# SwiGLU gate and up projections as 2x2 block products: seven products in place of eight, with bf16 weight sums held in DRAM, on eight cores

**Trace summary.** One profiled execution on the slowest core, in us unless ns is written; L12 is line 12 of the kernel. 1 busy time (PEld: TensorE's weight loads), 2 busy tenths in 40 slices (PEclk: granted clock), 3 DMA queues, 4 the chain that ended last, 5 costly groups with the idle time before them and its releaser, 6 DMA issues.

```text
span 3294.8 us, 47824 instructions; the slowest of 8 cores (3291.7 to 3294.8 us)
## 1 busy us (share of the span) xinstructions
PE 3132.8 (95%) x17008; PEld 1497.0 (45%) x17008; DVE 1295.1 (39%) x2588; ACT 1155.4 (35%) x1912; POOL 388.0 (12%) x726
## 2 busy tenths in 40 slices
PE   2999989999999999999999999999999999999989
PEld 1444434444444444444444444444444444444434
DVE  3234534552344523434324552345424343243331
ACT  2133333432326323274233331435223452235520
POOL 1110111011100111001110011101111011110010
PEclk9999989999999999999999999999999999999989
DMA  7896776899875998757986998778986869966587
GB/s 137 138 145 116 128 129 105 169 151 151 140 132 117 149 152 139 129 107 129 154 145 117 173 165 145 131 137 155 161 145 118 158 110 161 147 109 128 87 134 141
DMA packets 122772, 451.72 MB, mean 137 GB/s; under 512 B 13744, under 2 KB 14768, under 8 KB 122416
## 3 DMA queue, kind: packets, MB, share of 16 engines
q0 software_dynamic: 103824, 414.82, 75.8%
q1 hardware_dynamic: 18720, 33.85, 3.4%
HBM read 846.62 MB, written 16.78 MB: 262 GB/s over the span
## 4 chain that ended last, share of the span: by engine, by line
PE 89%; DVE 4%; ACT 3%; issue 2%; DMA 2%; SPq 0%; DVEq 0%; ACTq 0%
PE bank L469 18%; PE bank L483 17%; PE bank L473 17%; PE bank L504 10%; PE bank L547 3%; PE bank L576 3%; PE bank L563 3%; PE bank L551 3%; PE bank L516 3%; PE bank L388 2%; PE bank L568 2%; ACT actT L735 2%; PE bank L537 1%; DMA xres<-x 1%; PE bank L398 1%
## 5 line engine op out<-in xcount | busy, mean ns | idle before, releaser
L1057 POOL DMA_DIRECT2D ring<-ws x720 | 380.3, 531 | 2880.5 <-PE bank L473 1185.1
L469 PE MATMUL bank<-hT,ring 128*128 128x512 bf16 x2816 | 688.4, 388 | 19.3 <-DVE hT L805 7.6
L473 PE MATMUL bank<-hT,ring 128*128 128x512 bf16 x2816 | 668.6, 380 | 0.0
L483 PE MATMUL bank<-actT,ring 128*128 128x512 bf16 x2816 | 615.4, 379 | 0.0
L916 DVE TENSOR_TENSOR actT<-sg,bank 128x512 bf16<-128x512 f32 x352 | 241.7, 687 | 917.5 <-PE bank L473 701.4
L469 PEld LDWEIGHTS bank<-hT,ring 128*128 128x128 bf16 x2816 | 278.6, 100 | 372.3 <-issue 64.0
L735 ACT ACTIVATE actT<-bank,negM 128x512 bf16<-128x512 f32 (+3 forms) x640 | 351.9, 627 | 267.3 <-PE bank L516 231.4
L717 ACT ACTIVATE sg<-bank 128x512 f32<-128x512 f32 x352 | 207.6, 597 | 656.2 <-PE bank L469 652.9
L473 PEld LDWEIGHTS bank<-hT,ring 128*128 128x128 bf16 x2816 | 276.7, 98 | 336.1 <-issue 7.5
L483 PEld LDWEIGHTS bank<-actT,ring 128*128 128x128 bf16 x2816 | 274.7, 98 | 331.2 <-issue 5.6
L504 PE MATMUL bank<-hT,ring 128*128 128x512 bf16 x1536 | 361.6, 378 | 0.3 <-DMA ring<-ws 0.2
(11 more groups left out here) (111 smaller groups left out, 2299.5 us busy)
## 6 DMA issues: line engine op xcount, KB each, us to landing
ring<-ws POOLq DMA_DIRECT2D x352, 512.0 KB, 7.3
ring<-ws POOLq DMA_DIRECT2D x128, 704.0 KB, 9.0
ring<-ws POOLq DMA_DIRECT2D x64, 896.0 KB, 9.9
ring<-ws POOLq DMA_DIRECT2D x64, 768.0 KB, 9.4
ring<-ws POOLq DMA_DIRECT2D x104, 256.0 KB, 10.7
xres<-x SPq DMA_DIRECT2D x64, 256.0 KB, 7.7
out<-xres SPq DMA_DIRECT2D x64, 256.0 KB, 8.4
uqkv<-ws POOLq DMA_DIRECT2D x1, 1088.0 KB, 32.2
```

What stands on the lines that cost most here:

```text
L469: m = e.matmul(pg[:], lhsT=wv[:, 0, k, :], rhs=hT[:, k, :], start=(k == 0), stop=(k == 7))
L473: m = e.matmul(pu[:], lhsT=wv[:, 1, k, :], rhs=hT[:, k, :], start=(k == 0), stop=(k == 7))
L483: m = e.matmul(pd[:], lhsT=wv[:, k, :], rhs=actT[:, k, :], start=(k == 0), stop=(k == NFC - 1))
L1057: e.dma_start(out=ring[:, ring_off[i]:ring_off[i] + n], in_=ws_d[:, o:o + n]).then_inc(s_w[i % NWS], 16)
```

**Starting point.**

| what | value |
|---|---|
| times, us | 3303.09, 3551.16, 3636.41 (median 3551.16) |
| profiled execution | 3296.38 us; span of the slowest core 3294.8 us |
| TensorE busy | 3132.8 us, 95% of the span |
| VectorE / ScalarE / GpSimd busy | 39% / 35% / 12% |
| chain that ended last | TensorE 89%, VectorE 4%, ScalarE 3%, DMA 2% |
| gate (L469) and up (L473) matmuls | 2816 + 2816, 688.4 + 668.6 us busy |
| down matmuls (L483) | 2816, 615.4 us busy |
| granted TensorE clock, mean | 0.988 of full speed |

**Reference program.**

```python
def swiglu(h, w_gate, w_up, w_down):
    return (jax.nn.silu(h @ w_gate) * (h @ w_up)) @ w_down
# D_MODEL = 1024, D_FF = 2816, 16 x 2048 tokens, float32
x = x + 0.5 * swiglu(rmsnorm(x, ffn1_norm), ffn1_w_gate, ffn1_w_up, ffn1_w_down)
... # h = rmsnorm(x); latent attention + gated short convolution; x = x + merged @ w_out
x = x + 0.5 * swiglu(rmsnorm(x, ffn2_norm), ffn2_w_gate, ffn2_w_up, ffn2_w_down)
```

**Change tried.** The gate and up weights of two chunks form a 2x2 block matrix (128-feature chunk by half of the 1024 inputs), and the 512 tokens with the two input halves form another (`hA` blocks of 4 x 256). A *cell* of two chunks then takes seven products with sums of blocks (Winograd's form of Strassen's product), each of 2 x 4 matmuls with 256 columns, in place of 32 matmuls with 512 columns; three of the products are accumulated onto banks that hold an earlier one. VectorE puts the products together (`U2`, `U3`, `C22`, `C21`, `C12`), ScalarE applies silu by blocks, and the sums of the input blocks are made once a stage (`hsum`). The sums of the weight blocks are made by VectorE in token groups 0 and 1 and stored with the plain blocks as bf16 in DRAM (`cells_d`), from which the later groups load them: 17 of 22 cells in those two groups of each SwiGLU are still made in the plain way, and 71 of 88 cells of each SwiGLU in the new one. The ring shrinks from 14,336 to 9,600 elements, weights come in smaller pieces, and `hT` of the SwiGLU stages (`hA`) and of the mixer (`hB`) have one buffer each. The side work of the next stage is spread over other places.

```diff
+RING = 9600
+NCELL = NFC // 2
+HALF = G // 2
...
+CELL_PIECES = ((4, 1), (0, 2), (2, 1), (5, 2), (3, 1))
+
+PRODUCTS = ((1, 0, 0, 0, 0), (6, 1, 1, 0, 4), (7, 2, 1, 1, 5), (5, 3, 2, 0, 1), (2, 0, 3, 0, 2), (4, 2, 3, 1, 6), (3, 3, 4, 0, 3))
...
+    cells_d = {f: nc.dram_tensor("cells_" + f, [NCELL, 128, 7, 2, 512], BF16, kind="Internal").ap() for f in ("f1", "f2")}
...
-    hTb = [sb(f"hT{i}", [128, 8, G], BF16) for i in range(2)]
+    hA = sb("hA", [128, 7, 4, HALF], BF16)
+    hB = sb("hB", [128, 8, G], BF16)
...
+    P1c, U2, U3 = (cell[:, 512 * i:512 * i + 512] for i in range(3))
+    Cb = cell[:, 1536:3072].rearrange("p (j a n) -> p j a n", j=3, a=2)
+    s11 = cell[:, 3072:3328]
+    sg = [P1c, U2]
+    wsum = [cell[:, 1024 + 1024 * a:2048 + 1024 * a].bitcast(BF16).rearrange("p (j n) -> p j n", j=4) for a in range(2)]
...
+    def cells_of(st):
+        g = stages[st][1]
+        fast = {0: [], 1: list(range(5))}.get(g, list(range(NCELL)))
+        plain = {0: list(range(NCELL)), 1: list(range(5, NCELL))}.get(g, [])
+        return [(i, False) for i in plain] + [(i, True) for i in fast]
+    def stores_cell(st, i):
+        return i < 5 if stages[st][1] == 0 else stages[st][1] == 1 and i >= 5
...
+        def plain_chunk(st, f, c):
+            i, wt = weights(f"{f}gu{c}")
+            wv = wt.rearrange("p (a k m) -> p a k m", a=2, k=8)
+            for a, ended_by in enumerate(((act, "sg", st, c), (vec, "act", st, c))):
+                pb = bank(2 * (c % 2) + a, *ended_by)[:].rearrange("p (t n) -> p t n", t=2)
                 for k in range(8):
                     w.wait_ge(*vec.of("hT", st, k))
-                    m = e.matmul(pg[:], lhsT=wv[:, 0, k, :], rhs=hT[:, k, :], start=(k == 0), stop=(k == 7))
-                m.then_inc(*mm.up("gate", st, c))
-                pu = bank(2 * (c % 2) + 1, vec, "act", st, c)
-                for k in range(8):
-                    m = e.matmul(pu[:], lhsT=wv[:, 1, k, :], rhs=hT[:, k, :], start=(k == 0), stop=(k == 7))
-                m.then_inc(*mm.up("up", st, c))
-                piece_end(i)
-                side(sc, c)
+                    m = e.matmul(pb, lhsT=wv[:, a, k, :], rhs=hA[:, 2 * (k // 4):2 * (k // 4) + 2, k % 4, :],
+                                 start=(k == 0), stop=(k == 7))
+                m.then_inc(*mm.up(("gate", "up")[a], st, c))
+            piece_end(i)
+
+        def fast_cell(st, f, i, b0, sc, j):
+            ended_by = ((vec, "m11", st, i), (vec, "U2", st, i), (vec, "C21", st, i), (vec, "C12", st, i))
+            between = {2: (act, "P1c"), 4: (vec, "U3"), 3: (vec, "C22")}
+            open_piece = None
+            for p, b, q, at, block in PRODUCTS:
+                if open_piece is None or open_piece[0] != q:
+                    open_piece = (q,) + weights(f"{f}s{i}_{q}")
+                wv = open_piece[2].rearrange("p (j a k m) -> p j a k m", a=2, k=4, m=128)
+                if p in between:
+                    w.wait_ge(*between[p][0].of(between[p][1], st, i))
+                else:
+                    bank(b0 + b, *ended_by[b])
+                for k in range(4 * (block in (2, 3)), 4 * (block in (2, 3)) + 4):
+                    w.wait_ge(*vec.of("hT", st, k))
+                if block in (1, 4, 5, 6):
+                    w.wait_ge(*vec.of("T", st, block))
+                for a in range(2):
+                    for k in range(4):
+                        m = e.matmul(banks[b0 + b][:, a * HALF:(a + 1) * HALF], lhsT=wv[:, at, a, k, :], rhs=hA[:, block, k, :],
+                                     start=(p not in between and a == 0 and k == 0), stop=(k == 3), skip_group_check=True)
+                m.then_inc(*mm.up("P%d" % p, st, i))
+                if at == CELL_PIECES[q][1] - 1:
+                    piece_end(open_piece[1])
+                if p == 5:
+                    side(sc, 2 * j)
+
+        def ffn(st, f, sc):
+            own_banks = st + 1 < NST and stages[st + 1][0] == "mx"
+            for j, (i, fast) in enumerate(cells_of(st)):
+                if fast:
+                    fast_cell(st, f, i, 0 if own_banks else 4 * (j % 2), sc, j)
+                else:
+                    plain_chunk(st, f, 2 * i)
+                    side(sc, 2 * j)
+                    plain_chunk(st, f, 2 * i + 1)
+                side(sc, 2 * j + 1)
...
+                for h in range(2):
+                    i, wt = weights(f"{f}d{c}_{h}")
+                    wv = wt.rearrange("p (k m) -> p k m", k=11)
+                    for k in range(11):
+                        w.wait_ge(*vec.of("act", st, 11 * h + k))
+                        m = e.matmul(pd[:], lhsT=wv[:, k, :], rhs=actT[:, 11 * h + k, :], start=(h == 0 and k == 0),
+                                     stop=(h == 1 and k == 10))
+                    m.then_inc(*mm.up("down", st, c, h))
+                    piece_end(i)
...
+        def fast_cell(st, i, b0, sc, j):
+            w.wait_ge(*mm.of("P1", st, i))
+            if before["cell"] is not None:
+                w.wait_ge(*vec.of("m11", *before["cell"]))
+            for p in before["sg"]:
+                if p is not None:
+                    w.wait_ge(*vec.of("act", *p))
+            before["cell"] = (st, i)
+            e.activation(out=P1c, in_=banks[b0][:], func=AF.Copy).then_inc(*act.up("P1c", st, i))
+            w.wait_ge(*vec.of("C22", st, i))
+            e.activation(out=Cb[:, 2, 0, :], in_=Cb[:, 2, 0, :], func=AF.Silu).then_inc(*act.up("s22", st, i))
+            side(sc, 2 * j)
+            w.wait_ge(*mm.of("P2", st, i))
+            e.activation(out=s11, in_=banks[b0][:, 0:HALF], func=AF.Silu).then_inc(*act.up("s11", st, i))
+            w.wait_ge(*vec.of("C21", st, i))
+            e.activation(out=Cb[:, 1, 0, :], in_=Cb[:, 1, 0, :], func=AF.Silu).then_inc(*act.up("s21", st, i))
+            w.wait_ge(*vec.of("C12", st, i))
+            e.activation(out=Cb[:, 0, 0, :], in_=Cb[:, 0, 0, :], func=AF.Silu).then_inc(*act.up("s12", st, i))
...
+        def hsum(n):
+            B11, B12, B21, B22, T2, T3, T4 = (hA[:, j, :, :] for j in range(7))
+            w.wait_ge(*vec.of("hT", n, 7))
+            e.tensor_tensor(out=T3, in0=B22, in1=B12, op=ALU.subtract).then_inc(*vec.up("T", n, 5))
+            e.tensor_tensor(out=B12, in0=B12, in1=B11, op=ALU.subtract).then_inc(*vec.up("T", n, 1))
+            w.wait_ge(*vec.of("T", n, 1))
+            e.tensor_tensor(out=T2, in0=B22, in1=B12, op=ALU.subtract).then_inc(*vec.up("T", n, 4))
+            w.wait_ge(*vec.of("T", n, 4))
+            e.tensor_tensor(out=T4, in0=B21, in1=T2, op=ALU.subtract).then_inc(*vec.up("T", n, 6))
...
+        def weight_sums(st, f, i):
+            pair = []
+            for c in (2 * i, 2 * i + 1):
+                n = place_of.get((st, f"{f}gu{c}"), 0)
+                w.wait_ge(s_w[n % NWS], 16 * (n // NWS + 1))
+                o = ring_off[n] if ring_off else 0
+                pair.append(ring[:, o:o + FFN_GU].rearrange("p (a h n) -> p a h n", a=2, h=2))
+            for a in range(2):
+                A11, A12, A21, A22 = (pair[j // 2][:, a, j % 2, :] for j in range(4))
+                S2, S3, S1, S4 = (wsum[a][:, j, :] for j in range(4))
+                if stored[f, i]:
+                    w.wait_ge(s_sum[a], 16 * stored[f, i])
+                e.tensor_tensor(out=S1, in0=A21, in1=A22, op=ALU.add).then_inc(*vec.up())
+                w.wait_ge(*vec.last())
+                e.tensor_tensor(out=S2, in0=S1, in1=A11, op=ALU.subtract).then_inc(*vec.up())
+                e.tensor_tensor(out=S3, in0=A11, in1=A21, op=ALU.subtract).then_inc(*vec.up())
+                w.wait_ge(*vec.last())
+                e.tensor_tensor(out=S4, in0=A12, in1=S2, op=ALU.subtract).then_inc(*vec.up("S", f, i, a))
+        def fast_cell(st, f, i, b0, sc, j):
+            for a in range(2):
+                w.wait_ge(s_sum[a], 16 * sums_by[st])
+            w.wait_ge(*act.of("P1c", st, i))
+            w.wait_ge(*mm.of("P6", st, i))
+            e.tensor_tensor(out=U2, in0=banks[b0 + 1][:], in1=P1c, op=ALU.add).then_inc(*vec.up("U2", st, i))
+            w.wait_ge(*mm.of("P7", st, i))
+            w.wait_ge(*vec.of("U2", st, i))
+            e.tensor_tensor(out=U3, in0=banks[b0 + 2][:], in1=U2, op=ALU.add).then_inc(*vec.up("U3", st, i))
+            w.wait_ge(*mm.of("P5", st, i))
+            w.wait_ge(*vec.of("U3", st, i))
+            e.tensor_tensor(out=Cb[:, 2, :, :].rearrange("p a n -> p (a n)"), in0=banks[b0 + 3][:], in1=U3,
+                            op=ALU.add).then_inc(*vec.up("C22", st, i))
+            side(sc, 2 * j)
+            w.wait_ge(*act.of("s11", st, i))
+            e.tensor_tensor(out=act_f[:, 2 * i * G:2 * i * G + HALF], in0=banks[b0][:, HALF:G], in1=s11,
+                            op=ALU.mult).then_inc(*vec.up("m11", st, i))
+            w.wait_ge(*mm.of("P4", st, i))
+            e.tensor_tensor(out=Cb[:, 1, :, :].rearrange("p a n -> p (a n)"), in0=banks[b0 + 2][:], in1=U2,
```

(115 more changed lines are left out.)

144 lines of the change are left out of this document (81 added, 63 removed).

**After the run.** The kernel now needs 8.3% more time.

| | before | after |
|---|---|---|
| undisturbed runs, us | 3296.95, 3303.09 | 3570.51, 3577.20 |
| median of all four, us | 3427.12 | 3617.21 |
| ratio | | 1.083, 95% interval 1.077 to 1.089 |
| profiled span, slowest core | 3294.8 | 3568.9 |
| granted TensorE clock, mean of that core | 0.988 | 0.958 |

The kernel became 8.3% slower, some 274 us.

What follows compares the result with a forecast made beforehand. TensorE was taken to bound the kernel in the SwiGLU stages, with weight DMA right beside it. From 3,296 to 3,303 us, 121 - 16 - 20 - 20 - 15 = 50 us saved gave 3,250, range 3,175 to 3,345.

Steps and rivals of the forecast that it cites:

- The matmuls get shorter: 121 us, less 16: New SwiGLU cells: 56 matmuls of 256 columns, 5.97 us against 6.83, save 121 us; 2 ns more per matmul costs 16.
- keeps up on average: VectorE in new cells: about 4.8 us of operations in 6.1 us, side work beside it, was taken to suffice.
- 20 us for side work: Stages ahead of a mixer: next stage's token statistics fall into a cell and make a bank late, 20 us.
- Weight sums, 20 us for 22 cells: First groups: eight VectorE sums per cell, 5.6 to 10.4 us beside 6.8 us of matmuls; 15 to 100 us late, 20 taken.
- Short ring, 15 us of waiting: New cells' weight loads: 5.6 to 6.1 us per cell, ring holding little more than a cell; 15 us of waiting.
- The strongest way to slower: Short ring can't hide load time, TensorE waits about 1 us in 142 cells, sums cost 60 us more: about 3,385 us.

**Why the prediction was wrong.**

The prediction was 3,250 us, 50 us faster; measured were 3,570 to 3,577, 8.3% slower. Its step on TensorE held; two others failed, and one term was missing. Where parts of stages are given below, they are medians over the cores of a run.

- *The matmuls get shorter: 121 us, less 16.* Right as far as TensorE goes. A new cell's 56 matmuls take 6.1 us (the first cell of an f1 stage, which waits for nothing, lasts 6.1 us), as forecast, against 6.83. The Trainium skill, TensorE: Matmul & The Clock Gate, section "Wait — 56ns, not 53.3ns?", gives N / 2.4 GHz and 2.5 ns more from matmul to matmul, back to back; for 56 of 256 columns that makes an estimate of 6.1 us, and the trace agrees.
- *VectorE "keeps up on average", 20 us for side work.* This step failed. Busy time was added up (4.8 us of 6.1), but a cell is a chain that runs back and forth between VectorE, ScalarE and TensorE. With the side work of an f1 stage its loop is 7.19 us, 5.4 busy on VectorE and 1.8 waiting for ScalarE. So six f1 stages take 467 us of gate/up time where plain cells in the same kernel take 456. Ahead of a mixer, longer side chains fall into the cells: five f2 stages take 550 us against 475 with plain cells. With plain cells put back only where the chain of the first token tile falls, these stages took 494 us and the kernel 63 us less. Moving the f1 side work to the end of a cell gave 9 of 467 us: it stays in the loop there. The last stage has no side work in its cells; there the new cells gained under 2 us (79.5 against 81.2), where shorter matmuls alone offer 9.
- *Weight sums, 20 us for 22 cells.* This step failed too. The operations were smaller than forecast (0.42 us for 512 elements, eight of them, where 0.7 to 1.3 us for 1,024 were assumed, though the blocks in the diff have 512), and the cost was larger. The forecast looked at VectorE's load; what counts is how long the pieces of a pair stay in a ring of four or five: until its sums are made, and VectorE makes them only behind the cell's last multiplication. With the sums made and kept, and 20 of 22 cells' writes left out, gate/up of the four first stages took 474 us; with only the first cell of each SwiGLU summed and stored, 409: 65 us.
- *No term for the writes.* The DMA share of 1.04 in the gate/up window was in the prediction, and 40 MB of writes to DRAM in the diff; they were not put together. In group 1's f1 stage the writes hold 40% of the engines' time and the loads get 49%, where loads alone used 91%. Leaving 20 of 22 cells' writes out, sums kept, was worth 62 us of gate/up time (536 to 474) and 67 us of the kernel. The Trainium skill, Trainium Kernel Development and Optimization, section Key Constraints, says that DMAs issued from the SP, ACT and POOL queues run on the same 16 engines and interleave. The trace bears this out for SP and POOL in those shares. That a ring place waited for its own write to land, a theory formed after the result, fell: with that wait alone taken away the time was 3578.5 us.
- *Short ring, 15 us of waiting.* For plain cells it cost nothing that shows: 6.9 us a pair. New cells waited 36 us in all for their blocks, over twice the forecast, and still a small part of the loss. The strongest way to slower was this ring with 1 us of waiting in every cell; that is not what happened. The 3,385 us given for it is also no sum of the prediction's own terms: with 142 us of waiting for 15, and 60 more for the sums, its 3,250 becomes about 3,437.

The main cause, then, with all surroundings kept and every cell plain (a span of 3287 us) as the base: of the 266 us up to the changed kernel's 3553, 163 arise in the gate/up parts of groups 0 and 1, where the sums are made and stored: 62 by the writes, 65 by the sums and the hold by them, and 36 that stay with one cell stored (that cell's own sums and writes and the new cells of group 1, not taken apart). 86 arise in later groups, where new cells are slower than plain ones since VectorE and ScalarE set their length; the down parts add 13. Each kernel's parts come from one execution, and the changed kernel's eight cores took 528 to 543 us in the four first parts, so the split is good to some 10 us. Three things stay open, since no run changed them: a longer ring, the sums ahead of the cell's multiplications, and a second set of four banks for the new cells ahead of a mixer, which all use the same four.

**What to carry to other kernels.**

A product that saves matmul columns by adding operations on other engines has to be costed as a loop: follow one cell's chain through every engine, add the waits, and compare that period with the matmuls, with the side work in it. A one-time cost "paid in the first groups" has to be put against the engine that is full there: here a DMA share of 0.91 had no room for writes that took 0.40, though they went by another queue. And where work is moved between parts of a stage, read the parts against a kernel with the same places, or a shift (here 86 us out of gate/up and 85 into down, by side work that moved) looks like a gain and a loss.

**What was not expected of the hardware.**

- The granted clock took its own part of the time. Its mean fell from 0.988 to 0.958; 1 less that, times the span, is 38 us of full-speed time before and 150 after, of which some 30 and 107 us fall on stretches in which TensorE was busy. After a wait of 8.94 us for weights, the loads of TensorE show one matmul every 0.43 us, the 1.2 GHz level for 512 columns, and 32 matmuls took 8.80 us:

```profile
225.74 8.80 PE L525 MATMUL bank<-hA,ring 128*128 128x512 bf16 x32 [8.94 <-DMA ring<-ws]
226.12 0.15 PEld L525 LDWEIGHTS bank<-hA,ring 128*128 128x128 bf16 x1 [0.28 <-issue]
226.55 0.15 PEld L525 LDWEIGHTS bank<-hA,ring 128*128 128x128 bf16 x1 [0.28 <-issue]
```

- Single cores ran for some 160 us at a granted clock of 0.81, neither full speed nor the half of it, with TensorE busy almost throughout. In the run with only the first cell of each SwiGLU summed and stored, two cores did so from 79 us on, four others from some 320 us, and two never; in the profiled runs before and after no core did. The slowest core of that run and one that never did, in the same 160 us (PE, PEld, DVE, ACT, POOL, PEclk, DMA share, GB/s):

```profile
80.00:240.00 160.00, 159.56 (x602) 66.49 (x606) 43.15 (x64) 31.85 (x49) 23.66 (x45) 0.81 0.80 127
80.00:240.00 160.00, 160.00 (x822) 78.75 (x821) 51.79 (x78) 41.19 (x66) 30.86 (x59) 1.00 0.93 154
```

  So a difference of 20 us in a part was the clock of one core and not the kernel: gate/up of the first four stages took 431 us on the one and 408 on the other.

- VectorE adds two bf16 operands of 512 elements in 0.42 us, where 512 float32 elements take 0.69. The first of the weight sums in the timeline after:

```profile
235.26 0.42 DVE L1067 TENSOR_TENSOR cell<-ring 128x512 bf16<-128x512 bf16 x1
```

- Loads of stored bf16 blocks landed in 4.3 us (256 KB) and 4.8 us (512 KB) in the median, loads that convert float32 in 5.6 and 7.4 us for the same size landed (the latter in part beside the writes; with all cells plain 6.1 and 6.2).
